# Two compressions interleaved on two 32-column strips of TensorE, and the mixers' steps in a new order

## What was changed

The two compressions become one step. For each of 16 pieces the matmul of the keys goes to PSUM rows 0 to 31 and that of the values to rows 32 to 63 of one bank, that is to columns 0 to 31 and 32 to 63 of the array; VectorE copies the values from rows 32 to 63. One bank and one semaphore event fewer are used. On all three engines the mixers' steps are put in a new order: the compression comes two steps earlier on TensorE, before a projection part, and behind the turn of the memory's weights; at the start of the first layer the masks are cast behind a weight cast, and other steps move by a few places.

```diff
--- before.py
+++ after.py
@@ -841,81 +841,81 @@
...
         z = lambda b, j: z0 + zc(b, j)
+        high_to(z(1, 1))
         if l == 0:
             masks()
-        high_to(z(1, 1))
         z_out(0, 0)
         high_to(z(2, 0))
         z_out(0, 1)
+        feature("u", None)
         z_out(1, 0)
-        feature("u", None)
         z_out(1, 1)
         high_to(z(2, 1))
         conv_silu()
+        high_to(z(3, 0))
         lambda_exp()
+        high_to(z(3, 1))
         gates_exp()
-        high_to(z(3, 0))
         gates_ln()
-        high_to(z(3, 1))
-        z_out(2, 0)
         head_maps("mq", T_MQ, 1.0)
         high_to(z(4, 0))
+        z_out(2, 0)
...
@@ -1512,11 +1512,10 @@
 
         def compressed(part):
             if part == 0:
-                e.wait_ge(*at("pe_mix", l, "cmp", 0))
+                e.wait_ge(*at("pe_mix", l, "cmp"))
                 for q in range(2):
-                    e.tensor_copy(CS[0:32, 0, q * 64:(q + 1) * 64], bank(bank_of["cmp", 0])[0:32, 0:64]).then_inc(*sig("cs0", q))
-                e.wait_ge(*at("pe_mix", l, "cmp", 1))
-                e.tensor_copy(PC[0:32, 0:64], bank(bank_of["cmp", 1])[0:32, 0:64]).then_inc(*sig("pc"))
+                    e.tensor_copy(CS[0:32, 0, q * 64:(q + 1) * 64], bank(bank_of["cmp"])[0:32, 0:64]).then_inc(*sig("cs0", q))
+                e.tensor_copy(PC[0:32, 0:64], bank(bank_of["cmp"])[32:64, 0:64]).then_inc(*sig("pc"))
             else:
                 e.wait_ge(*at("pe_mix", l, "cmpT"))
                 e.wait_ge(*at("pool_set", l, "kb"))
@@ -1620,19 +1619,19 @@
...
         o0 = first["o", l]
         z = lambda b, j: z0 + zc(b, j)
-        lambda_start()
         low_to(z(1, 1))
         if l == 0:
             mask_low()
+        lambda_start()
         low_to(z(2, 0))
         memory_taps()
         low_to(z(2, 1))
+        low_to(z(3, 0))
         gates_start()
-        low_to(z(3, 0))
...
@@ -1640,66 +1639,66 @@
...
         blocks()
+        lambda_end()
         memory_tail(0)
+        shared_gate()
         rope("k", 3, Z[:, :, C_KS:C_KS + 256].rearrange("p t (h d) -> p t h d", h=2)[:, :, :, 0:64], 64, K_C64, K_S64, K_N64)
+        low_to(z(5, 0))
+        compressed(0)
         memory_tail(1)
-        shared_gate()
-        low_to(z(5, 0))
         soft("ks", 1)
-        compressed(0)
-        lambda_end()
+        compressed(1)
         low_to(z(5, 1))
-        compressed(1)
+        soft("kw", 1)
+        memory_out(0)
+        rope("b", 4, heads(C_BQ, 16, 32), 32, K_C32, K_S32, K_N32)
+        compress_soft(1)
+        soft("k", 0)
+        low_to(z(6, 0))
         weights("ks", 1)
-        soft("kw", 1)
-        rope("b", 4, heads(C_BQ, 16, 32), 32, K_C32, K_S32, K_N32)
...
@@ -2503,16 +2502,18 @@
                         else:
                             e.matmul(w[:, k * 64:(k + 1) * 64], m, Z[:, kt, col:col + 64], start=kt == 0, stop=kt == t)
 
-        def compressed(i):
-            w = single(("cmp", i), "dve_mix", l, *(("pc",) if i else ("cs0", 1)))
-            if i == 0:
-                e.wait_ge(*at("dma_cmp", l, 1))
-                e.wait_ge(*at("dve_mix", l, "blk", 1, 1))
+        def compressed():
+
+            w = single("cmp", "dve_mix", l, "pc")
+            e.wait_ge(*at("dma_cmp", l, 1))
+            e.wait_ge(*at("dve_mix", l, "blk", 1, 1))
             for q in range(16):
-                if q == 15:
-                    e.matmul(w[0:32, 0:64], BLK[i][:, q, :], CW[:, q, i, :], start=False, stop=True).then_inc(*up("pe_mix", l, "cmp", i))
-                else:
-                    e.matmul(w[0:32, 0:64], BLK[i][:, q, :], CW[:, q, i, :], start=q == 0, stop=False)
+                for i in range(2):
+                    o = w[32 * i:32 * i + 32, 0:64]
+                    if q == 15 and i:
+                        e.matmul(o, BLK[i][:, q, :], CW[:, q, i, :], start=False, stop=True).then_inc(*up("pe_mix", l, "cmp"))
+                    else:
+                        e.matmul(o, BLK[i][:, q, :], CW[:, q, i, :], start=q == 0, stop=q == 15)
 
         def compressed_turned():
             w = single("cmpT", "dve_mix", l, "kb", H - 1)
@@ -2599,81 +2600,80 @@
...
         feature("aq", tiles_of(C_AQ), "act_mix", l, "z", 2, 1)
+        feature("kc", kd, "act_mix", l, "kr", "c", 1, 1)
         spread(1)
-        feature("kc", kd, "act_mix", l, "kr", "c", 1, 1)
         z_part(3, 1, 0)
         z_part(3, 1, 1)
         z_part(4, 0, 0)
         scores("mem", 0)
+        feature("ar", tiles_of(C_AQ), "dve_mix", l, "rope", "aq", 3)
         z_part(4, 0, 1)
-        feature("ar", tiles_of(C_AQ), "dve_mix", l, "rope", "aq", 3)
+        turn("mem", 0)
         scores("mem", 1)
+        compressed()
         z_part(4, 1, 0)
         feature("ks", kd, "act_mix", l, "kr", "s", 1, 1)
-        compressed(0)
+        turn("mem", 1)
         scores("ks", 1)
-        compressed(1)
-        turn("mem", 0)
+        compressed_turned()
         z_part(4, 1, 1)
-        compressed_turned()
+        averages("mem", 0)
+        compress_scores(1)
         scores("kw", 1)
-        turn("mem", 1)
         z_part(5, 0, 0)
-        compress_scores(1)
-        averages("mem", 0)
+        z_part(5, 0, 1)
+        scores("k", 0)
+        feature("bq", tiles_of(C_BQ), "dve_mix", l, "rope", "b", 3)
+        feature("bk", tiles_of(C_BK), "dve_mix", l, "rope", "b", 3)
...
```

More of the change, by code:

```diff
@@ L854, in mixers @@
                 conv_silu()
+                high_to(z(3, 0))
                 lambda_exp()
+                high_to(z(3, 1))
                 gates_exp()
-                high_to(z(3, 0))
                 gates_ln()
-                high_to(z(3, 1))
-                z_out(2, 0)
                 head_maps("mq", T_MQ, 1.0)
                 high_to(z(4, 0))
+                z_out(2, 0)
                 z_out(2, 1)
-                out_sigmoid()
                 head_maps("mk", T_MK, 0.125)
                 doubled((C_KC, C_VC), "c", "act_mix", l, "z", 2, 1)
-                feature("aq", T_AQ)
+                out_sigmoid()
                 high_to(z(4, 1))
@@ L872, in mixers @@
                 memory_exps(1)
+                z_out(3, 1)
                 high_to(z(5, 0))
-                z_out(3, 1)
+                gate_exp()
+                feature("ar", T_AR, 0.125)
+                feature("aq", T_AQ)
+                high_to(z(5, 1))
+                turned("mem", 0)
                 doubled((C_KS, C_KW), "s", "dve_mix", l, "rope", "k", 3)
-                gate_exp()
+                z_out(4, 0)
                 feature("ks", T_KS)
-                feature("ar", T_AR, 0.125)
-                z_out(4, 0)
-                high_to(z(5, 1))
+                turned("mem", 1)
                 exps("ks", 1)
-                turned("mem", 0)
                 z_out(4, 1)
+                exps("kw", 1)
                 high_to(z(6, 0))
-                turned("mem", 1)
-                exps("kw", 1)
                 high_to(z(6, 1))
                 feature("bq", T_BQ, 32.0 ** -0.5)
+                feature("bk", T_BK)
                 compress_exp(1)
-                feature("bk", T_BK)
                 exps("k", 0)
+                turned("ks", 1)
                 z_out(5, 0)
-                turned("ks", 1)
+                high_to(o0)
                 turned("kw", 1)
                 exps("d0", 1)
+                group_high(2)
                 z_out(5, 1)
-                high_to(o0)
-                group_high(2)
+                high_to(o0 + 1)
                 turned("k", 0)
+                z_out(6, 0)
+                exps("d1", 1)
+                turned("d0", 1)
                 compress_exp(0)
-                exps("d1", 1)
-                z_out(6, 0)
                 z_out(6, 1)
-                turned("d0", 1)
                 feature("dq", T_DQ, 0.125)
@@ L908, in mixers @@
                 turned("d1", 1)
-                high_to(o0 + 1)
+                high_to(o0 + 2)
+                exps("dil", 1)
                 group_high(0)
-                exps("dil", 1)
                 turned("d", 0)
-                high_to(o0 + 2)
                 exps("dil", 0)
+                high_to(o0 + 3)
                 turned("dil", 1)
@@ L917, in mixers @@
                 group_high(1)
-                high_to(o0 + 3)
                 group_high(3)
@@ L1629, in mixers @@
                 low_to(z(2, 1))
+                low_to(z(3, 0))
                 gates_start()
-                low_to(z(3, 0))
+                low_to(z(3, 1))
                 gates_end()
@@ L1634, in mixers @@
                 gates_spread(0)
-                low_to(z(3, 1))
                 low_to(z(4, 0))
@@ L1651, in mixers @@
                 low_to(z(5, 1))
-                compressed(1)
+                soft("kw", 1)
[4 more added lines that the diff above has]
+                low_to(z(6, 0))
                 weights("ks", 1)
-                soft("kw", 1)
-                rope("b", 4, heads(C_BQ, 16, 32), 32, K_C32, K_S32, K_N32)
-                memory_out(0)
```

(74 more changed lines are left out.)

## The program it belongs to

```python
def nsa_mixer(q, k_cmp, v_cmp, ...):
    n_cmp = (seq - NSA_CMP_LEN) // NSA_CMP_STRIDE + 1          # 15
    blk_idx = np.arange(n_cmp)[:, None] * NSA_CMP_STRIDE + np.arange(NSA_CMP_LEN)[None, :]

    def compress(t, pos_emb, w):
        blocks = t[:, blk_idx] + pos_emb
        return blocks.reshape(bsz, n_cmp, NSA_CMP_LEN * HEAD_DIM) @ w

    kc = compress(k_cmp, cmp_pos[0], cmp_w[0])
    vc = compress(v_cmp, cmp_pos[1], cmp_w[1])
    ...
    p_cmp = masked_softmax(jnp.einsum('bshd,bnd->bhsn', q, kc) * scale, cmp_mask)
    o_cmp = jnp.einsum('bhsn,bnd->bshd', p_cmp.astype(vc.dtype), vc)
    ...

# one layer
z = h @ w_in[layer]          # 1024 x 2964, split into the inputs of the four mixers
o_a = nsa_mixer(...)         # selected, window and compressed attention
o_b = diff_mixer(...)        # difference of two softmaxes
o_c = mlstm_mixer(...)       # gated linear memory
o_d = dilated_mixer(...)     # dilated attention
x = x + concat(o_a, o_b, o_c, o_d) @ w_out[layer]
```

## Baseline

| | before |
|---|---|
| median of 3 runs | 2019.59 us (2019.43 to 2019.62) |
| the profiled execution | 2018.93 us |
| its span in the trace | 2017.1 us |
| PE busy | 1999.0 us, 99% of the span, 11118 records |
| DVE busy | 1339.8 us, 66% |
| ACT busy | 968.0 us, 48% |
| chain that ended last | PE 95%, DVE 1%, ACT 1%, DMA 1%, issue 1% |
| mean granted TensorE clock | 0.998 of full speed |

### One profiled run, no edit

How to read it: one execution, slowest core, us unless ns; L and a number is a source line. 1 busy time by engine, 2 the same in 40 slices (tenths; PEclk the granted TensorE clock), 3 DMA queues, 4 the chain that set the end, 5 groups by cost and what they waited for, 6 DMA issues and landing times.

```text
span 2017.1 us, 26524 instructions
## 1 busy us (share of the span) xinstructions
PE 1999.0 (99%) x11118; PEld 1682.1 (83%) x11118; DVE 1339.8 (66%) x1485; ACT 968.0 (48%) x1152; POOL 47.3 (2%) x89
## 2 busy tenths in 40 slices
PE   8999999999999999999999999999999999999998
PEld 6889888888988887788888688888888888778887
DVE  5876666677566775676558775567855567667555
ACT  6555444655444543444445554444544444345443
POOL 0000000000000000000000000000000000000000
PEclk9999999999999999999999999999999999999999
DMA  8325655523666555446557455546565555455553
GB/s 254 121 69 178 198 175 176 173 95 107 199 196 201 174 196 187 159 137 205 191 188 203 138 182 190 186 152 229 182 197 185 182 188 188 155 172 170 193 186 104
DMA packets 239416, 351.17 MB, mean 174 GB/s; under 512 B 15937, under 2 KB 134081, under 8 KB 239298
## 3 DMA queue, kind: packets, MB, share of 16 engines
q1 hardware_dynamic: 238722, 348.75, 53.0%
q10 hardware_dynamic: 576, 0.73, 0.1%
HBM read 344.31 MB, written 1.05 MB: 171 GB/s over the span
## 4 chain that ended last, share of the span: by engine, by line
PE 95%; DVE 1%; ACT 1%; DMA 1%; issue 1%; SPq 0%; ACTq 0%; DVEq 0%
PE psD L2178 19%; PE psD L2191 15%; PE psD L2192 15%; PE psD L2196 13%; PE psD L2182 9%; PE psD L2160 3%; PE psD L2159 3%; PE psD L2164 2%; PE psD L2194 2%; PE psD L2504 1%; DMA raw<-in_w_in 1%; PE psD L2458 1%; PE psD L2574 1%; PE psD L2575 1%; PE psD L2818 1%; PE psD L2275 1%
## 5 line engine op out<-in xcount | busy, mean ns | idle before, releaser
L1197 DVE TENSOR_TENSOR wl<-raw,wh 128x2048 fp32r<-128x2048 f32 (+2 forms) x327 | 723.8, 2219 | 276.7 <-ACT wh L664 276.5
L664 ACT ACTIVATE wh<-raw 128x2048 fp32r<-128x2048 f32 (+2 forms) x327 | 605.5, 1855 | 315.2 <-PE psD L2194 254.4
L2178 PE MATMUL psD<-AHL,wh 128*128 128x512 f32 x1664 | 586.8, 397 | 0.0
L2182 PE MATMUL psD<-AHL,wl 128*128 128x256 f32 x1560 | 436.8, 280 | 0.0
L2178 PEld LDWEIGHTS psD<-AHL,wh 128*128 128x128 f32 x1664 | 312.5, 188 | 76.6
L2191 PE MATMUL psD<-wh,HH 128*128 128x512 f32 x880 | 350.8, 399 | 0.0
L2192 PE MATMUL psD<-wl,HH 128*128 128x512 f32 x880 | 348.5, 396 | 0.0
L2196 PE MATMUL psD<-wh,HL 128*128 128x512 f32 x748 | 296.1, 396 | 0.0
L2182 PEld LDWEIGHTS psD<-AHL,wl 128*128 128x128 f32 x1560 | 294.2, 189 | 1.5
L2191 PE MATMUL psD<-wh,AHL 128*128 128x512 f32 (+3 forms) x516 | 198.9, 386 | 2.3 <-DVE AHL L1233 1.5
L2191 PEld LDWEIGHTS psD<-wh,HH 128*128 128x128 f32 x880 | 165.7, 188 | 41.0 <-DVE AR L1933 1.5
(11 more groups left out here) (393 smaller groups left out, 2258.8 us busy)
## 6 DMA issues: line engine op xcount, KB each, us to landing
raw<-in_mlp_w SPq DMA_DIRECT2D x128, 1024.0 KB, 5.4
raw<-in_ret_w_in SPq DMA_DIRECT2D x48, 1024.0 KB, 5.2
raw<-in_w_gate SPq DMA_DIRECT2D x20, 1024.0 KB, 5.3
raw<-in_w_up SPq DMA_DIRECT2D x20, 1024.0 KB, 5.3
raw<-in_w_down SPq DMA_DIRECT2D x20, 1024.0 KB, 5.5
raw<-in_ret_w_out SPq DMA_DIRECT2D x16, 1024.0 KB, 5.0
raw<-in_w_in SPq DMA_DIRECT2D x15, 1024.0 KB, 5.1
raw<-in_cf_w_pw SPq DMA_DIRECT2D x12, 1024.0 KB, 5.6
```

Of the source, the lines that this page charges most:

```text
L664: e.activation(wh[q % NHL][:, 0:kt * n], raw[q % NRAW][:, 0:kt * n], ACT.Copy).then_inc(*up("act_wh", q))
L1197: e.tensor_tensor(wl[q % NHL][:, 0:kt * n], raw[q % NRAW][:, 0:kt * n], wh[q % NHL][:, 0:kt * n].bitcast(F32), ALU.subtract).then_inc(*up( ...
L2178: e.matmul(o, hi[:, k, fs], both[:, k, :, :], start=k == 0, stop=False, skip_group_check=True)
L2182: e.matmul(o[:, S:2 * S], lo[:, k, fs], AH[:, k, :], start=False, stop=k == 7, skip_group_check=True)
```

## Timing with the edit

Run time stayed within half a per cent, down by 0.21%.

| | before | after |
|---|---|---|
| median of 12 runs each, taken side by side | 2019.64 us (2017.93 to 2021.97) | 2015.30 us (2014.23 to 2016.28) |
| the profiled execution | 2018.93 us | 2016.22 us |
| its span in the trace | 2017.1 us | 2014.1 us |
| PE records | 11118 | 11118 |

The ratio is 0.9979, with a 95% interval of 0.9971 to 0.9987: 4.3 us faster, between 2.6 and 5.9 us.

The account below looks back on a forecast made before the run. The prediction took TensorE's queue to bound both mixer layers. From 2019.6 us it took off 3.4 for the strips and 0.3 for the mask casts, with nothing net for the other reordering: 2015.9 us, range 2014.0 to 2018.6.

Parts of the forecast that it names:

- What bounds the mixers: Both mixer layers: TensorE, busy 99% of the span, sets the time, so shortening its queue shortens the run, barring new waits.
- Strips side by side: Compressed keys and values: 64 records alternating on two strips take about 2.1 us instead of 3.8; 3.4 us saved in two layers.
- A floor of issue at 50 ns: Compression matmuls: strips save only 0.4 us a layer, steps moved ahead wait for VectorE about 1 us a layer; 2021 us.
- The masks at the start, 0.3 us: Start: mask casts moved behind a weight cast can give back part of TensorE's 0.6 us wait on ScalarE; 0.3 us.
- The rest of the new order, nothing net: Other moved steps: counted as nothing net; TensorE hardly waits before, and a unit turned too early may wait some tenths.
- The sum: Whole kernel: 2019.6 - 3.4 - 0.3 = 2015.9 us, range 2014.0 to 2018.6.
- The likeliest outcome named: Whole kernel: a time within 0.2%, given 0.48, against 0.44 for faster by over 0.2% and 0.08 for slower.

## Review

### Why the prediction was nearly right in time, and which terms were off

The main cause of the measured 4.3 us (ratio 0.9979, 0.9971 to 0.9987): the two compressions of a layer run side by side on two strips of 32 columns of TensorE. They took 3.80 us of its queue in each of the two mixer layers and now take 1.92, that is 3.8 us in all, and TensorE sets the time there. With this alone put into the kernel before, every later step on the PSUM bank that it had had, the time was 2014.97 us against 2019.81; with the new order and the two chains one after the other it was 2018.41 us against 2019.47, not clear of noise.

- **What bounds the mixers.** The prediction put TensorE's queue as the bound and carried a shorter queue to the end in full. That held: from the first head map to the feed-forward the two layers shrank by 2.19 and 2.17 us, and the whole by 4.3.
- **Strips side by side.** It inferred from the depthwise convolution (50 ns from matmul to matmul on four strips, for four times the columns) that two strips overlap, and expected 3.80 us to fall to 2.1, without a working for that figure. Right mechanism, gain slightly small: 1.92 us, 28 ns from start to start against 57. Both halves of it are needed: with two strips in turn, not alternating, the step took 3.50 us; alternating on one strip it took 3.69. The Trainium skill's page "TensorEngine Tiling (Array Packing)", section "Key Properties", says that tiles work independently and can load weights and multiply in parallel; the trace agrees, with two matmuls started 7 ns apart and each strip keeping its own step of 56 ns.
- **A floor of issue at 50 ns.** This was its strongest way to a slower kernel. There is none at 50: the matmuls follow each other at 28 ns on average, and those of a pair at 7 ns. The trace of the kernel before spoke against such a floor already: the 50 ns of the convolution are an average over four matmuls that start within 0.02 us and a pause of 0.2 us behind them (its lines are under the hardware below).
- **The masks at the start, 0.3 us.** This step failed. It said that casting the masks behind a weight cast gives back half of TensorE's wait of 0.6 us at the head maps. With the start's old order put back into the changed kernel the time was 2015.14 us against 2015.30. At full clock the wait was 0.63, 0.39 and 0.50 us in three kernels with the old start (the one before and the two that put the strips into it), and 0.82 and 0.64 in two with the new one (chains in turn, and both on one strip). In the changed kernel's trace the wait is absent, but so it is with the old start put back: in both TensorE had come late from a stretch at its lower clock. The prediction took the name of the last releaser (ScalarE) for the cause. ScalarE itself was waiting: in the kernel before, its cast of a weight chunk waited 1.68 us for a DMA, until 34.68 us, when the mask casts had been over for ten microseconds. That the DMA sets the wait is read from the traces; no run changed it.
- **The rest of the new order, nothing net.** Nearly right as a sum, wrong as a picture. In the old order the faster step gave back 0.6 us a layer, 1.2 us in all, and the kernel was only 2.6 us faster. The step frees one PSUM bank, so all later steps take the bank of the step ahead of them; the averages of the joint unit fell on the bank that the output takes next, and the first output product waited for VectorE (0.95 us behind the compressed output instead of 0.30). With one bank passed over, the wait was gone. The new order avoids it in another way, by putting those averages behind the first output product. Over the strips with the old banks it saves 0.16 to 0.20 us a layer (120.25 and 120.28 us to 120.09 and 120.08); what these tenths are was not tried, and they are below what the times can tell.
- **What joining alone gives.** The prediction had no term for it. One joined step on a single strip took 3.69 us instead of 3.80: 0.11 us. With the two chains one after the other on two strips it took 3.50, because the end of one chain overlaps the start of the other there. The Trainium skill's page "TensorEngine Tiling (Array Packing)", section "Key Properties", states that a change of the tiling mode drains TensorE; the 0.11 us agrees with that, as the joined step is entered once where the two were entered twice, but no run shows a drain by itself.
- **The sum.** 3.4 + 0.3 + 0 = 3.7 us was forecast; the stretches give 4.36 us: the step on two strips 3.8, the neighbouring steps and the order about 0.6, the start nothing. That the sum came so near is partly luck: the 0.3 us that never came stands against 0.4 us too little for the strips and 0.6 us that it had counted at nothing. The likeliest outcome named was a time within 0.2% (0.48); the measured gain is 0.21%, and its interval of 0.13 to 0.29% leaves open on which side it lies.

### What to carry to other kernels

Two independent chains of matmuls that fill 32 columns each took half the time here when they alternated on two column strips (1.92 us against 3.80). They had to differ in strip and to alternate: one of the two alone left 3.69 or 3.50 us.

Before a wait is put down to the engine that ended it, look at what that engine was waiting for itself. Here ScalarE's name stood at the wait, and a DMA was behind it.

When a step leaves a rotation of buffers, look who inherits which buffer: a step far behind it can land on a buffer that is wanted at once, and here that cost 0.6 of 2.0 us a layer until the banks or the order were set again.

For a change of 0.2%, compare a stretch of the trace between two events that don't move: its length repeated to 0.04 us between the layers, where whole executions spread over 2 to 4 us.

### What the runs showed of the hardware

Two strips took matmuls of 64 columns side by side: in the changed kernel they start in pairs, one on each strip, 7 ns apart, and the next pair 56 ns after the first. So each strip kept the step of a chain that has TensorE to itself. The depthwise convolution of the kernel before, with 256 columns on four strips, shows the same form. Its timeline of PE, 1115.4 to 1116.2 us:

```profile
1115.82 0.39 PE L2860 MATMUL psD<-AR 128*32 128x256 f32 x3
1115.84 0.38 PE L2858 MATMUL psD<-AR 128*32 128x256 f32 x1
1116.03 0.40 PE L2860 MATMUL psD<-AR 128*32 128x256 f32 x4
```

Four matmuls start within 0.02 us, the next four 0.2 us behind them. A strip's step was thus about 0.21 us for 256 columns and 0.056 us for 64, nearly in the ratio of the columns. The Trainium skill's page "TensorEngine Tiling (Array Packing)", section "Instruction Overhead", states about 60 cycles of overhead for a matmul, so that fewer columns than that save nothing; the chains on strips have 64 columns or more in every run, so no run shows this.

At the start, TensorE's clock fell to its lower level (1.2 GHz) after a wait of 1.9 us in two kernels, the changed one and the one with its old start: from 20.3 to 23.3 us its matmuls of 512 columns lasted 0.63 us instead of 0.39, and the granted clock means 0.83 of full speed from 20 to 30 us. Both reach the head maps 19.0 us after the first product behind the wait, where the others take 17.9 to 18.3. In the kernel with the chains in turn a wait of 2.3 us at the same place left the clock at 1.00, and one of 2.4 us did in the kernel that alternates on one strip. What decides between them stays open.
